# Finer first transfers, two full units first, one more weight slot and plain tile order in the last V unit, in an eight-core hybrid layer kernel

## The chip, the cores and the metric

The kernel runs on the 8 cores of one Trainium2 chip as one program; the cores share no data. The metric is device microseconds of the slowest core. A core has a matrix engine (PE), a vector engine (DVE), a scalar engine (ACT), a general engine (POOL) and a queue engine (SP), with 16 DMA engines behind the queues.

## The reference

One layer of a hybrid model: softmax attention with two maps per head and a state-space mixer read the same normed input; their outputs are joined, projected, and followed by an MLP and a gated embedding. 512 prompt rows and 8 sample rows with a paged cache.

```
u = rmsnorm(h, g_mix)
q, k, v, z, xbc, dt = split(u @ w_in)
o_attn = rmsnorm(diff_attention(q, k, v, lam), w_subln) * 0.8
x, B, C = silu(causal_conv(xbc));  y = ssd(x, dt, a, B, C)
o_ssm = grouped_rmsnorm((y + d_skip * x) * silu(z)) * w_ssm_norm
h = h + concat(o_attn, o_ssm) @ w_out
h = h + square(relu(rmsnorm(h, g_ffn) @ w_up)) @ w_down
h = h + rmsnorm(p @ w_ple) * sigmoid(h @ w_ple_gate)
y = rmsnorm(h, g_final)
```

For the samples the past keys and values come from 16 cache pages of 128 rows each.

## The kernel before, in words

Every core holds 64 prompt rows of its own and one sample row, and reads all weights. All weights stand in memory as **units** of 128 x 2048 numbers (1 MB), in the order of the list `UNITS`; there are 206 of them, counted here from 0. Each unit goes through the same steps: SP loads it into a *raw slot*; ACT copies it rounded to the matrix engine's fast format (`wh`, line 520, the "hi" part); DVE subtracts that from the raw unit, in place (`wl`, line 793, the "lo" part); PE multiplies with hi and lo. `hi_upto` and `lo_upto` say how far ACT and DVE go ahead of PE; `AHEAD` gives the unit for each step. `unit_done` counts the units that PE has finished.

**First part, units 0 to 43.** The full units X, B, K and V multiply all 516 columns of the normed input `uhl`, which is itself a hi and a lo part: 64 matrix instructions with the hi weights (line 1319), 32 with the lo weights (line 1338). The own units Q, Z and C produce only the core's rows (lines 1367 and 1371, 8 and 4 instructions). The order is X0, Q0, Q1, X1, Q2, Q3, X2 and so on, then C, B, K and V. In this part there are 4 raw slots (0 to 3) and 3 hi slots (4 to 6). At the very start ACT and DVE also make `uhl` from `x` (lines 528 and 801), 16 tiles of 128 rows, and the squares of `x`: ACT squares four tiles at a time (line 540), DVE adds them up (line 808), PE sums over the partitions (line 1304, inside X1), ACT and DVE make `rstd` (lines 552 and 830), and only then can the first full unit be read from PSUM (line 857).

**Second part, units 44 to 205.** PLE (2 units), OUT (16), UP (64), DN (64), GT (16), each with 12 or, for the whole unit, 8 + 4 matrix instructions on the core's rows. `uhl` is dead by then, and slots 7 to 12 lie in its memory. A slot there comes free when the tiles of `uhl` under it have been used for the last time, by unit V7, the last of the first part: `last_full_unit` (line 1351) goes through V7 tile by tile and counts `tiles_dead`. It takes tiles 11 to 15 first and counts them as one, since `mix`, the stationary operand of OUT, is written over them; then tiles 0 to 10. There are 8 raw slots and 5 hi slots in this part (`RAW_LATER`, `HI_LATER`).

SP issues all loads of units in order; before each it waits until the unit that last used the slot is done (`BEFORE`), or until the tiles are dead (`wait_dead`). So the order of the work is written out by hand: each engine runs one fixed list, and waits on counters. The names that the change touches:

```
RAW_LATER = [V_RAW[4], V_RAW[5], V_HI[5], V_RAW[6], 7, 8, 9, V_RAW[7]]
HI_LATER = [V_HI[6], 10, V_HI[7], 11, 12]
AHEAD = [n + (1 if k in ("QZ", "C", "K", "V") or (k == "Vlo" and t >= 6) else 2) for n, (k, t) in ...]
LATE = KT // 2
```

From tile `LATE` on, X0's lo products are made together with its hi products. POOL gathers the cache pages with indirect transfers (line 1233) into four page buffers.

Of the kernel before, what the change touches and what calls it, by code (L numbers as in the profile page):

```python
# [1784 lines left out]
```

## Time and profile before

| | us |
|---|---|
| median of 3 runs | 984.42 |
| lowest, highest | 984.33, 1037.5 |
| span of the profiled execution, slowest core | 975.3 |
| PE busy | 907.8 (93%) |
| DVE busy | 719.9 (74%) |
| ACT busy | 510.0 (52%) |
| POOL busy | 124.6 (13%) |
| bytes moved | 242.30 MB, mean 248 GB/s |

The span runs from the first to the last instruction of the slowest core; it is 9.1 us shorter than the median of the runs, which counts the launch too. In the page's 40 slices of 24.4 us the DMA engines are at 9 tenths in the first slice, at 3 to 7 tenths through the middle, and at 9 tenths or more from the 20th slice to the 39th. A line of the chain of waits says which work the end was waiting for at that time; a share of busy time alone doesn't.

### The profile page before, as it was taken

The numbers are of one execution on the slowest core, as the hardware profiler recorded it, in microseconds if no ns is written. First come the engines' busy times: TensorE is split into PE (matmuls) and PEld (weight loads), VectorE is DVE, ScalarE is ACT, GpSimd is POOL, SyncE is SP. The second block draws the span as 40 slices with busy tenths as digits, with TensorE's granted clock in tenths as the row PEclk, the third lists the DMA queues.
The fourth block names the chain that finished last, engine by engine and source line by source line (L and its number), as shares of the span: only waits on it lengthen the run. The fifth ranks groups of instructions, "written<-read, shape, count | busy, mean of one in ns | idle before, by whom it ended". The sixth has DMA issues, their size and how long they took to land.

```text
span 975.3 us, 14605 instructions; the slowest of 8 cores (969.0 to 975.3 us)
## 1 busy us (share of the span) xinstructions
PE 907.8 (93%) x5329; PEld 663.4 (68%) x5329; DVE 719.9 (74%) x628; ACT 510.0 (52%) x448; POOL 124.6 (13%) x111
## 2 busy tenths in 40 slices
PE   2799999999999979999999999999999999999995
PEld 2688889899799979998655655555554545545453
DVE  4977565466458975787799998787877777777784
ACT  4734443434111323322877877777766666666673
POOL 0011011122236820542000030000000000000000
PEclk9999999999999989999999999999999999999998
DMA  9744564534456643567899999999999999999990
GB/s 284 237 130 130 171 201 147 173 99 99 87 171 199 205 161 82 153 233 248 261 327 342 344 332 343 343 346 332 343 340 345 334 340 344 340 336 342 344 317 31
DMA packets 41445, 242.30 MB, mean 248 GB/s; under 512 B 8992, under 2 KB 9504, under 8 KB 14624
## 3 DMA queue, kind: packets, MB, share of 16 engines
q1 hardware_dynamic: 30528, 220.45, 68.3%
q0 software_dynamic: 4608, 16.78, 5.7%
q10 hardware_dynamic: 6240, 4.14, 1.5%
q8 instruction: 44, 0.72, 0.3%
q14 instruction: 25, 0.20, 0.1%
HBM read 239.19 MB, written 2.17 MB: 247 GB/s over the span
## 4 chain that ended last, share of the span: by engine, by line
PE 47%; DMA 27%; DVE 12%; issue 7%; ACT 6%; POOL 2%; SPq 0%; DVEq 0%; ACTq 0%; POOLq 0%
DMA raw<-in_w 26%; PE ps L1367 13%; PE ps L1319 13%; PE ps L1371 8%; PE ps L1338 7%; DVE wl L793 5%; ACT wh L520 4%; DMA page<-in_cache_k,pidx 1%; PE ps L1413 1%; DVE sc L996 1%; PE ps L1593 1%; PE ps L1583 1%; DVE page L995 1%; POOL xtok L1229 1%; DVE vsum L1057 1%
## 5 line engine op out<-in xcount | busy, mean ns | idle before, releaser
L793 DVE TENSOR_TENSOR wl<-raw,wh 128x2048 fp32r<-128x2048 f32 x207 | 481.0, 2331 | 114.6 <-ACT wh L520 113.6
L520 ACT ACTIVATE wh<-raw 128x2048 fp32r<-128x2048 f32 x207 | 392.2, 1905 | 125.3 <-DMA raw<-in_w 120.3
L1319 PE MATMUL ps<-uhl,wh 128*128 128x258 f32 x1600 | 207.0, 290 | 21.9 <-ACT wh L520 16.4
L1319 PEld LDWEIGHTS ps<-uhl,wh 128*128 128x128 f32 x1600 | 200.4, 194 | 28.7 <-issue 27.9
L1367 PE MATMUL ps<-wh,u 128*65 128x512 f32 x640 | 161.8, 394 | 1.2 <-ACT wh L520 0.7
L1367 PEld LDWEIGHTS ps<-wh,u 128*65 128x65 f32 x640 | 84.3, 136 | 59.3 <-issue 4.2
L1338 PE MATMUL ps<-uhl,wl 128*128 128x258 f32 x784 | 100.8, 286 | 2.0 <-DVE wl L793 2.0
L1338 PEld LDWEIGHTS ps<-uhl,wl 128*128 128x128 f32 x784 | 97.3, 192 | 2.7 <-issue 2.6
L1367 PE MATMUL ps<-wh,hid 128*65 128x512 f32 x384 | 96.7, 394 | 1.1 <-ACT wh L520 0.9
L1371 PE MATMUL ps<-wl,u 128*65 128x512 f32 x320 | 87.7, 395 | 5.1 <-DVE wl L793 4.8
L1367 PEld LDWEIGHTS ps<-wh,hid 128*65 128x65 f32 x384 | 51.0, 135 | 40.3 <-issue 6.6
L1371 PEld LDWEIGHTS ps<-wl,u 128*65 128x65 f32 x320 | 41.8, 135 | 40.6 <-issue 13.9
L1367 PE MATMUL ps<-wh,mix 128*65 128x512 f32 x256 | 64.9, 395 | 0.4 <-ACT wh L520 0.4
L1371 PE MATMUL ps<-wl,hid 128*65 128x512 f32 x192 | 53.2, 399 | 7.0 <-DVE wl L793 6.1
L1284 POOL TENSOR_TENSOR et<-et,ry 128x396 f32<-128x396 f32 x1 | 0.9, 949 | 394.0 <-DVE ry L1168 394.0
L1367 PEld LDWEIGHTS ps<-wh,mix 128*65 128x65 f32 x256 | 33.9, 136 | 23.5 <-issue 0.9
L1371 PEld LDWEIGHTS ps<-wl,hid 128*65 128x65 f32 x192 | 22.9, 135 | 35.2 <-issue 24.7
L568 ACT ACTIVATE cs<-xr,vec 128x512 f32<-128x512 f32 x10 | 8.2, 819 | 63.4 <-DVE xr L857 43.2
L1367 PE MATMUL ps<-wh,uhl 128*65 128x512 f32 (+1 forms) x160 | 36.8, 374 | 1.5 <-ACT wh L520 1.5
L1371 PE MATMUL ps<-wl,mix 128*65 128x512 f32 x128 | 35.0, 395 | 0.8 <-DVE wl L793 0.6
L857 DVE TENSOR_TENSOR xr<-ps,rstd 128x516 f32<-128x516 f32 x18 | 12.4, 691 | 30.8 <-PE ps L1338 30.6
L877 DVE SCALAR_TENSOR_TENSOR cs<-xr,vec,cs 128x512 f32<-128x512 f32 x30 | 22.6, 752 | 12.5 <-ACT cs L568 10.4
(310 smaller groups left out, 761.9 us busy)
## 6 DMA issues: line engine op xcount, KB each, us to landing
raw<-in_w SPq DMA_DIRECT2D x205, 1024.0 KB, 17.8
xt<-in_x SPq DMA_DIRECT2D x4, 1032.0 KB, 15.5
raw<-in_w SPq DMA_DIRECT2D x2, 512.0 KB, 17.3
tab<-in_tables ACTq DMA_DIRECT2D x1, 651.0 KB, 10.3
ht<-in_x ACTq DMA_DIRECT2D x1, 528.0 KB, 6.7
st<-in_state ACTq DMA_DIRECT2D x1, 512.0 KB, 3.7
out_ssm_p<-xdd ACTq DMA_DIRECT2D x1, 512.0 KB, 2.9
out_ssm_s<-st ACTq DMA_DIRECT2D x1, 512.0 KB, 3.2
```

What stands on the lines that cost most here:

```text
L520: A(wh[HSLOT[w]][:, part_], raw[SLOT[w]][:, part_], ACT.Copy).then_inc(hi_done, 1)
L793: tt(wl[SLOT[w]][:, part_], raw[SLOT[w]][:, part_], wh[HSLOT[w]][:, part_].bitcast(F32), ALU.subtract).then_inc(lo_done, 1)
L857: tt(pair(dst, TH), ps[:, bank_pair(f):bank_pair(f) + 2, 0:TH], pair(rstd, TH), ALU.mult)\
L877: ins = stt(cs[n % 2], xr[n % 2][:, i:i + SEQ], cw[:, n, i:i + 1], cs[n % 2], ALU.mult, ALU.add)
L995: step(tt(page[b], page[b], qbc, ALU.mult))
L996: dve.tensor_reduce(sc[:, p], page[b].rearrange("p (h n) -> p h n", n=DK), AX, ALU.add)\
L1057: ins = stt(vsum[:, cols], page[p % 4][:, cols], ws[:, p, h:h + 1], vsum[:, cols], ALU.mult, ALU.add)
L1229: tt(heads(xtok[:, c]), heads(xtok[:, c]), bc2(wfac[:, c], HD), ALU.mult).then_inc(xdd_pool, 1)
L1319: mm(ps[:, bank_pair(f) + i, 0:TH], block_of(w, k, False), uhl[:, k, part_, i * TH:(i + 1) * TH], start=k == 0 and part_ == 0, stop=False)
L1338: last = mm(ps[:, bank_pair(f) + i, 0:TH], block_of(w, k, True), uhl[:, k, 0, i * TH:(i + 1) * TH], start=False, stop=k == (LATE if w == 0 ...
L1367: mm(acc, stationary_of(rows[q], part_), moving_of(q, False), start=first and q == 0 and part_ == 0, stop=False)
L1371: last = mm(acc, stationary_of(rows[q], 0), moving_of(q, True), start=False, stop=final and q == len(rows) - 1)
```

## The change

It has four pieces.

1. **Transfers at the start.** `x` comes in 8 pieces of two tiles in place of 4 of four. Unit 0 comes in two halves, placed among them. The 16 columns of `g_mix`, which ACT and DVE need for the first tile, are a small tensor of their own, loaded first; the rest of the vectors, and the tables, the page list, `w_dt` and `p`, are issued by ACT after all tiles of `uhl`. ACT does one tiny activation before any data is needed.
2. **Order at the start.** X1 becomes unit 1, ahead of Q0 and Q1. `sum_of_squares` moves from the middle of X1 to between Q0 and Q1. DVE adds up squares with three elementwise additions in place of four reductions. `LATE` is 4 in place of 8.
3. **Slots of the second part.** A slot 13 is added, with memory of its own that is taken from the scratch of POOL's transfers (`dynamic_dma_scratch_size=4096`). There are now 10 raw slots and 4 hi slots. Slot 13 is the first of them, for unit 44.
4. **V7.** Its tiles are taken in order 0 to 15, each counted alone. `mix` is written after V7 is done. ACT and DVE split unit 45 one step earlier, before the step's other work.

Semaphores are merged here and there without another order or wait, and are left out below.

```diff
+UNITS[1:4] = [("X", 1)] + UNITS[1:3]
-RAW_LATER = [V_RAW[4], V_RAW[5], V_HI[5], V_RAW[6], 7, 8, 9, V_RAW[7]]
-HI_LATER = [V_HI[6], 10, V_HI[7], 11, 12]
+SPARE = 13
+RAW_LATER = [SPARE, V_RAW[4], V_RAW[5], V_HI[5], V_RAW[6], 7, 8, 9, 10, V_RAW[7]]
+HI_LATER = [V_HI[6], 11, 12, V_HI[7]]
-DEAD_AT = {i: min(((i - N_FIRST + 1) * SLOT_BYTES - 1) // TILE_BYTES + 1, OWN_TILES[0])
-           for i in range(N_FIRST, N_SLOTS)}
+DEAD_AT = {i: ((i - N_FIRST + 1) * SLOT_BYTES - 1) // TILE_BYTES + 1 for i in range(N_FIRST, N_SLOTS)}
-AHEAD = [n + (1 if k in ("QZ", "C", "K", "V") or (k == "Vlo" and t >= 6) else 2) for n, (k, t) in zip(UNITS_BY, ORDER)]
+AHEAD = [n + (1 if k in ("QZ", "C", "K", "V") or (k, t) == ("Vlo", 6) else 2) for n, (k, t) in zip(UNITS_BY, ORDER)]
...
+            sp.dma_start(gmix, d["g_mix"]).then_inc(g_in, 16)
+            for c in range(KT // 2):
+                sp.dma_start(xt[:, 2 * c:2 * c + 2], d["x"][:, 2 * c:2 * c + 2]).then_inc(x_in[c], 16)
+                if c in (0, 3):
+                    part_ = halves(0)[c // 3]
+                    sp.dma_start(raw[SLOT[0]][:, part_], d["w"][0][:, part_])\
...
+            act.wait_ge(init, 1)
+            step(A(md[:, 0:1], epsc[:, 0:1], ACT.Copy))
+            act.wait_ge(g_in, 16)
+            for c in range(KT // 2):
                 act.wait_ge(x_in[c], 16)
+                for k in range(2 * c, 2 * c + 2):
+                    A(uhl[:, k, 0], xt[:, k], ACT.Copy, scale=gmix[:, k:k + 1]).then_inc(u_hi, 1)
+                if c in (0, 3):
+                    split_hi(0, c // 3)
+            emitted[0] = 1
+            act.dma_start(vec, d["vectors"]).then_inc(vec_in, 16)
+            act.dma_start(tab, d["tables"]).then_inc(tab_in, 16)
...
                 if s == S_TWO - 1:
-                    act.wait_ge(tiles_dead, 1)
+                    act.wait_ge(unit_done, W_V7 + 1)
                     A(mix[:, XT:KT, 0], yt, ACT.Copy).then_inc(mixs_hi, 1)
...
+            dve.wait_ge(x_sq, 2)
+            tt(part, sqs[0], sqs[1], ALU.add).then_inc(x_red, 1)
+            lo_upto(3)
+            for c in range(2, 4):
                 dve.wait_ge(x_sq, c + 1)
-                dve.tensor_reduce(part[:, c], sqs[c % 2].rearrange("p k n -> p n k"), AX, ALU.add).then_inc(x_red, 1)
+                dve.wait_ge(x_red, c - 1)
+                tt(part, part, sqs[c % 2], ALU.add).then_inc(x_red, 1)
...
-            LATE = KT // 2
+            LATE = 4
...
+                if (kind, t) == ("X", 1):
+                    own_unit(STEP_UNITS[1][0])
+                    sum_of_squares()
+                    own_unit(STEP_UNITS[1][1])
+                elif kind in ("X", "B") or s == 1:
+                    u = ("X", 1) if s == 1 else (kind, t)
+                    full_hi(u)
+                    full_lo(u)
...
-    nc = bass.Bass("TRN2", target_bir_lowering=False)
+    nc = bass.Bass("TRN2", target_bir_lowering=False, dynamic_dma_scratch_size=4096)
```

How the lists of instructions stand, at three places. First PE, at the end of unit X0 and after it; `part` is the sum of squares, `wh` and `wl` carry slot numbers. Before:

```order
L1338 MATMUL ps<-uhl_43,wl0_52 128x258 x16
L1367 MATMUL ps<-wh5_61,uhl_43 65x512 x8
L1371 MATMUL ps<-wl1_53,uhl_43 65x512 x4
L1367 MATMUL ps<-wh6_62,uhl_43 65x512 x8
L1371 MATMUL ps<-wl2_54,uhl_43 65x512 x4
L1319 MATMUL ps<-uhl_43,wh4_60 128x258 x36
L1304 MATMUL ps<-part_91,ones_113 128x258 x8
L1319 MATMUL ps<-uhl_43,wh4_60 128x258 x28
L1338 MATMUL ps<-uhl_43,wl3_55 128x258 x32
```

and in the change:

```order
L1362 MATMUL ps<-uhl_43,wl0_54 128x258 x8
L1345 MATMUL ps<-uhl_43,wh5_65 128x258 x64
L1362 MATMUL ps<-uhl_43,wl1_55 128x258 x32
L1387 MATMUL ps<-wh6_66,uhl_43 65x512 x8
L1391 MATMUL ps<-wl2_56,uhl_43 65x512 x4
L1328 MATMUL ps<-part_94,ones_116 128x258 x8
L1387 MATMUL ps<-wh4_64,uhl_43 65x512 x8
L1391 MATMUL ps<-wl3_57,uhl_43 65x512 x4
```

X1 (64 + 32) stands ahead of Q0 and Q1 (8 + 4 each), the sum of squares between those two; slot 1, which Q0 left after 12 short instructions, is now left by X1 after 96.

Second, SP's loads from unit 43 on, before:

```order
L493 DMA raw3_47<-in_w 128x2048
L493 DMA raw0_44<-in_w 128x2048
L493 DMA raw1_45<-in_w 128x2048
L493 DMA raw6_48<-in_w 128x2048
L493 DMA raw2_46<-in_w 128x2048
L493 DMA raw7_49<-in_w 128x2048
L493 DMA raw8_50<-in_w 128x2048
L493 DMA raw9_51<-in_w 128x2048
L493 DMA raw3_47<-in_w 128x2048
L493 DMA raw0_44<-in_w 128x2048
```

and in the change:

```order
L502 DMA raw3_47<-in_w 128x2048
L502 DMA raw13_53<-in_w 128x2048
L502 DMA raw0_44<-in_w 128x2048
L502 DMA raw1_45<-in_w 128x2048
L502 DMA raw6_48<-in_w 128x2048
L502 DMA raw2_46<-in_w 128x2048
L502 DMA raw7_49<-in_w 128x2048
L502 DMA raw8_50<-in_w 128x2048
L502 DMA raw9_51<-in_w 128x2048
L502 DMA raw10_52<-in_w 128x2048
L502 DMA raw3_47<-in_w 128x2048
L502 DMA raw13_53<-in_w 128x2048
```

Between the two loads of slot 3 there are ten loads with 9 other slots used, where there were eight with 7.

Third, DVE around the end of V7 (`xr1` is V7 read from PSUM, `vsum` the sum of the cache's values, `mix` the lo part of OUT's operand), before:

```order
L793 TENSOR_TENSOR wl0_52<-raw0_44,wh4_60 128x2048
L1049 TENSOR_TENSOR vsum_110<-vsum_110,page1_83 128x1024
L1057 SCALAR_TENSOR_TENSOR vsum_110<-page2_84,ws_171,vsum_110 128x128 x8
L1083 COPY xo_116<-ps 128x64
L838 TENSOR_TENSOR mix_66<-yt_115,mix_66 128x8x66
L857 TENSOR_TENSOR xr1_93<-ps,rstd_107 128x516
L1049 TENSOR_TENSOR vsum_110<-vsum_110,page3_85 128x1024
L1083 COPY xo_116<-ps 128x64
L793 TENSOR_TENSOR wl1_53<-raw1_45,wh10_63 128x2048
```

and in the change:

```order
L806 TENSOR_TENSOR wl13_63<-raw13_53,wh4_64 128x2048
L1073 TENSOR_TENSOR vsum_113<-vsum_113,page1_86 128x1024
L1081 SCALAR_TENSOR_TENSOR vsum_113<-page2_87,ws_175,vsum_113 128x128 x8
L1107 COPY xo_120<-ps 128x64
L806 TENSOR_TENSOR wl0_54<-raw0_44,wh11_67 128x2048
L862 TENSOR_TENSOR mix_69<-yt_119,mix_69 128x8x66
L881 TENSOR_TENSOR xr1_96<-ps,rstd_110 128x516
L1073 TENSOR_TENSOR vsum_113<-vsum_113,page3_88 128x1024
L1107 COPY xo_120<-ps 128x64
```

The lo part of unit 45 moved from behind the reading of V7 to ahead of it.

## Rows read from the trace of the kernel before

**Rows 1.** Windows: length, busy us of PE, PEld, DVE, ACT, POOL (count), clock, DMA share, GB/s.
```profile
0.00:10.00 10.00, 0.00 (x0) 0.00 (x0) 0.00 (x0) 0.71 (x1) 0.55 (x7) 1.00 0.79 227
10.00:20.00 10.00, 4.78 (x28) 4.81 (x29) 5.78 (x9) 8.08 (x11) 0.00 (x0) 1.00 0.98 321
100.00:200.00 100.00, 100.00 (x730) 87.72 (x729) 55.72 (x45) 41.08 (x35) 8.53 (x15) 1.00 0.55 169
700.00:800.00 100.00, 94.71 (x400) 50.69 (x399) 76.63 (x40) 64.00 (x41) 0.00 (x0) 1.00 1.00 341
```
**Rows 2.** Chain of waits, 640 to 700 us: start, length, what the end waited for.
```profile
649.33 19.54 DMA raw<-in_w
668.96 1.93 ACT wh L520
670.97 2.30 DVE wl L793
```
**Rows 3.** Tile raw, 640 to 930 us: loads of units (ns, first and last start); landing.
```profile
L493 SPq DMA_DIRECT2D raw<-in_w x93: 327/328/328, 640.8 to 927.3; - x93
DMA to landing us min/median/max: 17.9/19.2/20.3
```
**Rows 4.** Tile raw, 577 to 612 us: the same.
```profile
L493 SPq DMA_DIRECT2D raw<-in_w x12: 327/328/328, 580.4 to 611.6; - x12
```
**Rows 5.** Instructions in order, 9 to 77 us: start, length, operation, [idle before it].
```profile
9.29 1.28 ACT L528 ACT_TABLE_LOAD   x1 [9.29 <-DMA vec<-in_vectors]
15.22 5.49 PE L1319 MATMUL ps<-uhl,wh 128*128 128x258 f32 x32 [15.22 <-ACT wh L520]
41.44 1.25 PE L1371 MATMUL ps<-wl,uhl 128*65 128x512 f32 x4 [4.46 <-DVE wl L793]
48.70 6.68 DVE L793 TENSOR_TENSOR wl<-raw,wh 128x2048 fp32r<-128x2048 f32 x3
58.99 3.38 DVE L830 RECIPROCAL rstd<-rstd 128x516 f32<-128x516 f32 x1 [0.53 <-ACT rstd L552]
66.17 7.94 PE L1319 MATMUL ps<-uhl,wh 128*128 128x258 f32 x64 [0.78 <-ACT wh L520]
76.08 5.61 PE L1338 MATMUL ps<-uhl,wl 128*128 128x258 f32 x32 [1.96 <-DVE wl L793]
```
**Rows 6.** Window just after PE's idle time ahead of 41.44 us, columns as in Rows 1.
```profile
43.00:46.00 3.00, 2.94 (x15) 2.97 (x16) 3.00 (x2) 3.00 (x2) 0.00 (x0) 0.55 0.77 235
```
**Rows 7.** Tile raw, the one load issued at 42.8 us: its time to landing.
```profile
DMA to landing us min/median/max: 5.2/5.2/5.2
```
**Rows 8.** Page, DMA issues: operands, queue, kind, count, KB each, us to landing.
```profile
raw<-in_w SPq DMA_DIRECT2D x2, 512.0 KB, 17.3
tab<-in_tables ACTq DMA_DIRECT2D x1, 651.0 KB, 10.3
```
**Rows 9.** SP's loads of units 48, 51 and 52, in order: start, length.
```profile
452.19 0.33 SPq L493 DMA_DIRECT2D raw<-in_w  x1
459.96 0.33 SPq L493 DMA_DIRECT2D raw<-in_w  x1
467.14 0.33 SPq L493 DMA_DIRECT2D raw<-in_w  x1
```
**Rows 10.** Windows around the end of V7, columns as in Rows 1.
```profile
444.00:467.00 23.00, 21.20 (x163) 19.33 (x162) 14.82 (x31) 7.44 (x12) 3.54 (x2) 1.00 0.79 284
467.00:484.00 17.00, 16.21 (x94) 11.00 (x93) 13.50 (x9) 15.15 (x17) 0.98 (x2) 1.00 0.88 244
```
**Rows 11.** Instructions in order, 461 to 465 us, columns as in Rows 5.
```profile
461.19 0.70 DVE L857 TENSOR_TENSOR xr<-ps,rstd 128x516 f32<-128x516 f32 x1
464.04 1.17 PE L1367 MATMUL ps<-wh,phl 128*65 128x512 f32 x4
```
**Rows 12.** Line 1233, gathers of pages: ns min/median/max, first and last start; landing.
```profile
L1233 POOL DMA_INDIRECT page<-in_cache_k,pidx x16: 937/1174/2859, 261.1 to 335.7; - x16
DMA to landing us min/median/max: 4.1/5.7/9.1
```

More of the change, by code:

```diff
@@ L502, in _, with split_hi @@
             step = Chain(act, act_step)
-            act.dma_start(vec, d["vectors"]).then_inc(vec_in, 16)
             emitted = [0]
+            def split_hi(w, i):
+                if i == 0:
+                    act.wait_ge(landed[SLOT[w]], 16 * LANDING[w])
+                elif w:
+                    act.wait_ge(end_landed, 16)
+                else:
+                    act.wait_ge(start_landed, 16)
+                part_ = halves(w)[i]
+                A(wh[HSLOT[w]][:, part_], raw[SLOT[w]][:, part_], ACT.Copy).then_inc(hi_done, 1)
             def hi_upto(n):
@@ L514, in hi_upto @@
                         wait_dead(act, HSLOT[w])
-                    for i, part_ in enumerate(halves(w)):
-                        if i:
-                            act.wait_ge(end_landed, 16)
-                        else:
-                            act.wait_ge(landed[SLOT[w]], 16 * LANDING[w])
-                        A(wh[HSLOT[w]][:, part_], raw[SLOT[w]][:, part_], ACT.Copy).then_inc(hi_done, 1)
+                    for i in range(len(halves(w))):
+                        split_hi(w, i)
@@ L521, in hi_upto @@
                     emitted[0] = w + 1
-            act.wait_ge(vec_in, 16)
-            for c in range(4):
+            act.wait_ge(init, 1)
+            step(A(md[:, 0:1], epsc[:, 0:1], ACT.Copy))
+            act.wait_ge(g_in, 16)
+            for c in range(KT // 2):
                 act.wait_ge(x_in[c], 16)
-                for k in range(4 * c, 4 * c + 4):
-                    A(uhl[:, k, 0], xt[:, k], ACT.Copy, scale=V["g_mix"][:, k:k + 1]).then_inc(u_hi, 1)
-                if c == 0:
-                    hi_upto(1)
-                if c == 2:
-                    act.dma_start(tab, d["tables"]).then_inc(tab_in, 16)
-                    act.dma_start(ptab, d["pages"]).then_inc(pt_in, 16)
-                    act.dma_start(wdt, d["w_dt"]).then_inc(wdt_in, 16)
-                    act.dma_start(pin, d["p"]).then_inc(p_in, 16)
@@ L785, in _, with split_lo @@
             emitted = [0]
+            def split_lo(w, i):
+                part_ = halves(w)[i]
+                dve.wait_ge(hi_done, pieces(w, i))
+                tt(wl[SLOT[w]][:, part_], raw[SLOT[w]][:, part_], wh[HSLOT[w]][:, part_].bitcast(F32),
+                   ALU.subtract).then_inc(lo_done, 1)
             def lo_upto(n):
@@ L1332, in full_lo @@
                 w, f = W[u], FULL[u]
-                pe.wait_ge(lo_done, w + 1)
+                pe.wait_ge(lo_done, pieces(w, len(halves(w)) - 1))
                 for k in range(KT):
@@ L1346, in last_full_unit @@
                 wait_read(pe, f - 2)
[L1347 removed]
+                pe.wait_ge(lo_done, pieces(w, 0))
                 for k in tiles:
```

167 lines of the change are left out of this document (79 added, 88 removed).

## The prediction

> **What bounds the kernel now.** I read the stages first. In the middle stages PE never pauses while the DMA engines are half idle; from 700 to 800 us it is the other way round, DMA at 1.00 and 341 GB/s, PE with gaps [rows 1]. The chain of waits agrees: it runs through the load of a unit (19.54 us from issue to landing), ACT's hi part, DVE's lo part [rows 2]. Loads follow each other there at (927.3 - 640.8) / 92 = 3.11 us, which is 1.05 MB at 337 GB/s, and a load takes 19.2 us, so some six stand in line [rows 3]. A little earlier, from 577 to 612 us, the loads are issued at (611.6 - 580.4) / 11 = 2.84 us each, since a slot comes free at PE's pace [rows 4]. So there are three stages: a start that waits for data, a long stretch to the end of V7 (460 us) that PE mostly paces, and a second part that is paced by DMA for good once PE has used up its lead, shortly before 640 us. The end then is: when the DMA queue becomes full for good, plus the bytes still to come at that moment. Two things can be won: that moment comes earlier, or fewer bytes are left at it. PE's or DVE's work in the last 300 us is free.
>
> **The start.** PE begins at 15.22 us: ACT waits until 9.29 us for the vectors, which carry g_mix, and then loads its table for 1.28 us [rows 5]. Both go: g_mix is 8 KB, and the table load has no data to wait for. But PE's first instruction is no term of the sum, since X0 can't end before x is there. x and unit 0 are 5.28 MB. 2.27 MB come in the first 10 us and 321 GB/s after that [rows 1], so they are in at 10 + 3.01 / 0.321 = 19.4 us, and X1, now the next unit, at 22.6 us. ACT has its last tile done about 1.3 us after x, then issues five DMAs (estimated to 22.1 us), squares four tiles (2064 columns, I take the 1.93 of a hi part [rows 2]) and only then splits X1: 24.0 to 26.0 us. X0 is over by 23, so PE idles some 3 us, and starts X1 at 26.0.
>
> X1 is 96 instructions. At 7.94 / 64 = 0.124 us each [rows 5] this is 11.9 us. After an idle time of 4.46 us [rows 5] the clock granted was 0.55 over 3 us, at the lower level of 1.2 GHz, and PE did 15 instructions in them instead of 24 [rows 6]; I add 1.4 us for the like. X1 ends at 39.3 us.
>
> What follows decides the start, and is the price of the new order: unit 5 (Q3) uses slot 1, which X1 now holds to its end. Its load, issued at 39.3, lands after 5.2 us [rows 7], at 44.5; hi 1.93 and lo 2.30 [rows 2] with their hand-overs end at 48.9. Before, DVE ended the same lo part at 48.70 + 6.68 = 55.4 us, being kept by the four reductions [rows 5]. Three additions cost what a lo part costs, 3 x 2.3 = 6.9 us, and fit ahead of 39 us. Behind unit 5's lo part everything stands in the old order (the small splits, lambda, the root, the 3.38 us reciprocal at 58.99, reading X0, the split of X2, X2 at 66.17 [rows 5]), so X2 starts 6.5 us earlier, at 59.7. The sum of squares, now after Q0, is over by 46 us and isn't late. PE is idle for about 5 us before X2, so I expect the lower clock at X2's beginning. Before, PE idled 1.96 us inside X2, and its 32 lo instructions took 5.61 us where 32 at full clock take 4.0 [rows 5]; the slow stretch now falls under that same wait for DVE. That is 1.6 us more. **Term 1: 6.5 + 1.6 = 8.1 us.** From X2 to V7 nothing is changed; the stretch moves as a whole, and its cover (gathers, small loads) is tied to the same steps.
>
> Bounds of term 1. ACT's five transfers (1.1 MB) go beside X1's. The 651 KB of tables took 10.3 us before beside unit loads [rows 8]; if all 1.1 MB came ahead of X1, it would be 3.3 us later: 4.8. If the clock stays up at X1, 1.4 more: 9.5. The page "DMA: Bandwidth & Descriptors" of the Trainium skill (Queues, rings and completion order) says that a DMA engine takes turns between queues packet by packet. By that rule the small packets of ACT's queue cost X1 less than their share, and I stay near the upper bound.
>
> Smaller transfers: x pieces are 516 KB in place of 1032. The two 512 KB halves of the last unit took 17.3 us to land in the full queue, no more than whole units [rows 8]. In a queue that is never empty I cost them at nothing; SP's own 0.33 us for a load [rows 9], times 6 more, is hidden behind the 19 us of data. What it costs if that cover is gone is a rival below.
>
> **The second part.** Before, at the end of V7 (459.96) SP issued unit 51 [rows 9]. Slot 52 only came free when PE had finished PLE0, at 467.14, and then the queue was empty: from 444 to 467 DMA was busy 0.79 [rows 10]. In the change, unit 44 goes into the spare slot some units before V7, without a wait. Slots 7 to 10 need 2, 4, 6 and 8 tiles of V7, without the five own tiles ahead of them; a tile is 6 instructions, 6 x 0.124 = 0.74 us, so slot 7, loaded at 452.19 before [rows 9], is loaded 3.7 us earlier, and unit 53 goes out at V7's end. Six loads in 20 us fit at 3.11 each. When PLE0 is done, two more units are on the chip than before (10 raw slots for 8), and every later load n + 2 leaves when load n did. Two units fewer remain: 2 x 3.11 = 6.2 us. The price is in the handover. DVE's lo part of unit 45, 2.30 us, now stands ahead of reading V7 [rows 11], on which ACT's copy, the last attention products and PLE0 at 464.04 wait. Unit 45 was not late before, so its earlier split buys PE nothing: PE is 2.3 us later at PLE0, and so are the slots. DMA is not full then, 0.88 from 467 to 484 us [rows 10], so this delay counts. **Term 2: 6.2 - 2.3 = 3.9 us**, with bounds 0 (PE hands over still later) and 6.2 (the delay is made up by 484 us, as ACT has one split less there).
>
> PE's lead grows by 6.2 us, used up at 3.11 - 2.84 = 0.27 us a unit in 23 units more [rows 3, 4]; over 70 units are then left, so DMA still sets the end. Four hi slots in place of five: hi part n waits for unit n - 4. Hi, lo and PE's last four instructions take 1.93 + 2.30 + 1.1 us [rows 2, 5], 5.4 us, against 4 x 2.84; free. mix is written after V7 instead of 3 us before; OUT needs it 12 us later; free.
>
> **Sum.** 8.1 + 3.9 = 12.0 us off the span of 975.3 us gives 963.3; the median of the runs shown, 984.42, lies 9.1 us above that span, and with the same 9.1 the forecast is **972.4 us**, 1.2% faster.
>
> **Rivals.**
> - *Only the start pays.* The handover or a slower PE takes all of term 2: 984.4 - 8.1 = 976.3. For it: DVE and ACT are already busy 13.5 and 15.2 of 17 us there [rows 10]. Against: a slot more can't be taken back once DMA is full.
> - *More than forecast.* Both terms at their upper bounds, 9.5 + 6.2: 968.7, or a little below if the clock helps again.
> - *Small transfers pay for themselves.* Each of the 6 further transfers ahead of X1 adds its own dead time to the queue. The nearest row for a dead time is a lone load, 5.2 us for what takes 3.11 in line, so 2.1 each [rows 3, 7]: 12.6 us at the start against 8.1, or 984.4 + 12.6 - 12.0 = 985.0. Against: DMA is 0.98 busy from 10 to 20 us with several transfers in line [rows 1]. The same page of the Trainium skill (Anatomy of one DMA, Bandwidth) gives 2.0 us fixed per transfer and advises 1 MiB and more, which speaks for this rival.
> - *Slower: the gathers lose their ring.* Their scratch is 4096 bytes a partition now. If it held fewer than two gathers, POOL would have to wait for each one's landing: 1.2 + 5.7 = 6.9 us a page, where the K pages follow at (335.7 - 261.1) / 15 = 5.0 [rows 12]. That is 28 us over the K pages, which are on PE's path in that stage, and some 9 for the V pages: 972.4 + 37 = 1009. It decides only from that point; with room for four gathers nothing changes. 
>
> **How the numbers follow.** Forecast 0.55; only the start 0.15; more than forecast 0.18; small transfers 0.07; gathers 0.04; the rest 0.01. The range must hold 8 in 10: it leaves out the last two rivals and the edges of the others, 965 to 981. 2% (19.7 us) is about what a measurement of this kernel can tell from no change. Faster by more than that needs 964.7, below the upper bounds of both terms: 0.05. Slower by more, only with the gathers: 0.04. Same: 0.91.
>
> **What would show it.** The reciprocal of rstd near 52.5 us instead of 58.99, X2 near 59.7, and DVE waiting for unit 5 before it; if the reciprocal comes after 55, term 1 is wrong. V7 over near 452 us. PLE0 6.4 us after V7's end, where it was 464.04 - 459.96 = 4.1; if it is 4.1 again, term 2 is 6.2. DMA busy at least 0.9 in the 20 us before V7 ends. Loads at 3.11 us in the later stages; at another rate the whole sum fails, as 150 units times a difference of 0.02 us is 3 us. K pages still 5.0 us apart.

## The result, and the profile after

| | before | with the change |
|---|---|---|
| median of 15 runs, us | 985.47 | 978.59 |
| ratio of undisturbed runs | 1 | 0.9939, 95% interval 0.9926 to 0.9952 |
| spans of the profiled execution, us | 969.0 to 975.3 | 968.9 to 975.6 |
| granted TensorE clock, mean of a core | 0.983 to 0.987 | 0.979 to 0.985 |

The kernel is faster by 0.61%, 6.0 us, half of the 12.0 us forecast. (Some executions, of either kernel, show a whole die at a lower clock and take some per cent longer; the ratios use the other, undisturbed ones alone, the medians of this table all.) One execution can't show 6 us: the profiled spans of the two kernels are alike, while three profiled executions of the changed kernel had longest spans of 975.6, 968.9 and 971.1 us.

Windows of the changed kernel, core 1, in the columns of [rows 1]:
```profile
0.00:10.00 10.00, 0.00 (x0) 0.00 (x0) 1.42 (x2) 2.83 (x4) 0.55 (x7) 1.00 0.72 157
10.00:20.00 10.00, 6.93 (x29) 6.43 (x30) 6.38 (x9) 7.26 (x10) 0.00 (x0) 1.00 0.98 310
100.00:200.00 100.00, 100.00 (x731) 87.90 (x729) 55.11 (x44) 41.07 (x35) 8.44 (x15) 1.00 0.53 169
700.00:800.00 100.00, 94.42 (x396) 50.26 (x396) 75.55 (x39) 63.94 (x41) 0.00 (x0) 1.00 1.00 338
```
The stages are the same three. In the first 10 us DMA moves 157 GB/s where it moved 227 [rows 1]: data comes later, not earlier. Core 1 is an extreme case, though: over the eight cores the means are 170 and 213 GB/s, and 0.24 MB of the old 2.13 MB were the vectors, which the change loads later. Two places need a closer look.

**The start.** SP's queue, instructions in order (start, length, operation, count), core 1:
```profile
2.45 3.87 SPq L491 DMA_DIRECT2D xt<-in_x  x3
6.37 1.44 SPq L494 DMA_DIRECT2D raw<-in_w  x1
7.85 3.56 SPq L491 DMA_DIRECT2D xt<-in_x  x4
11.45 18.43 SPq L502 DMA_DIRECT2D raw<-in_w  x4
```
And ACT, DVE and PE on the same core, with the idle time before and its releaser in brackets:
```profile
25.09 0.73 ACT L544 ACTIVATE uhl<-xt,gmix 128x516 fp32r<-128x516 f32 x1 [1.40 <-DMA xt<-in_x]
29.63 1.89 ACT L523 ACTIVATE wh<-raw 128x2048 fp32r<-128x2048 f32 x1
31.66 9.43 PE L1345 MATMUL ps<-uhl,wh 128*128 128x258 f32 x64 [2.19 <-ACT wh L523]
51.35 1.92 ACT L523 ACTIVATE wh<-raw 128x2048 fp32r<-128x2048 f32 x1 [4.01 <-DMA raw<-in_w]
53.37 2.29 DVE L806 TENSOR_TENSOR wl<-raw,wh 128x2048 fp32r<-128x2048 f32 x1 [3.23 <-ACT wh L523]
59.30 3.38 DVE L854 RECIPROCAL rstd<-rstd 128x516 f32<-128x516 f32 x1 [0.53 <-ACT rstd L567]
66.47 9.57 PE L1345 MATMUL ps<-uhl,wh 128*128 128x258 f32 x64 [6.96 <-ACT wh L523]
```
x is all there at 25.1 us and X1's hi part starts at 29.6. ACT then waits 4.01 us for unit 5. On this core the reciprocal starts at 59.30 and X2 at 66.47, 0.3 us later than before [rows 5]; the mean over the cores is 0.8 us earlier (table below). Meanwhile DMA stands still, since unit 5 waits for X1's slot:
```profile
40.00:45.00 5.00, 5.00 (x43) 4.91 (x42) 4.89 (x3) 1.79 (x1) 0.00 (x0) 1.00 0.00 0
```

**The handover** from V7 to the second part. Between V7 and PLE0, the first unit of the second part, DVE reads V7 from PSUM (`xr`), ACT copies `wt`, and PE makes the last attention products from it (`wt,vtok`); PLE0 is `wh,phl`. Core 0 of the kernel before, in order. V7 ends at 462.46, when SP issues its next load:
```profile
462.46 11.83 SPq L493 DMA_DIRECT2D raw<-in_w  x3
462.63 0.70 DVE L857 TENSOR_TENSOR xr<-ps,rstd 128x516 f32<-128x516 f32 x1 [0.50 <-PE ps L1351]
464.20 1.08 PE L1562 MATMUL ps<-wt,vtok 128*128 128x64 f32 x8 [0.98 <-ACT wt L680]
465.47 1.17 PE L1367 MATMUL ps<-wh,phl 128*65 128x512 f32 x4
```
Core 0 of the changed kernel, where V7 ends at 458.43:
```profile
457.39 2.29 DVE L806 TENSOR_TENSOR wl<-raw,wh 128x2048 fp32r<-128x2048 f32 x1
458.43 11.22 SPq L502 DMA_DIRECT2D raw<-in_w  x2
458.45 0.65 ACT L575 ACTIVATE mix<-yt 128x528 fp32r<-128x528 f32 x1 [1.22 <-PE ps L1375]
459.59 0.70 DVE L862 TENSOR_TENSOR mix<-yt,mix 128x528 fp32r<-128x528 f32 x1
460.21 0.69 DVE L881 TENSOR_TENSOR xr<-ps,rstd 128x516 f32<-128x516 f32 x1
461.77 1.89 PE L1587 MATMUL ps<-wt,vtok 128*128 128x64 f32 x8 [2.58 <-ACT wt L695]
464.17 2.06 PE L1387 MATMUL ps<-wh,phl 128*65 128x512 f32 x4
```
Ahead of the reading of V7 (xr) stand two things now: unit 45's lo part, which ends at 459.68, and the lo part of mix, which can't start before mix's copy on ACT is done, at 459.10; that copy waits for V7's end. The reading starts 1.78 us after V7's end in place of 0.17, and PE stands for 2.58 us in place of 0.98. What follows runs slower, 1.89 us for what took 1.08. The windows that begin 3.5 us after V7's end, before and after:
```profile
465.96:472.96 7.00, 7.00 (x44) 5.26 (x43) 4.56 (x3) 6.53 (x6) 0.99 (x2) 1.00 0.96 363
```
```profile
461.93:468.93 7.00, 7.00 (x24) 4.92 (x25) 2.06 (x3) 4.28 (x3) 0.00 (x0) 0.52 0.65 238
```
The granted clock is 0.52, the lower level of 1.2 GHz, over 7 us: 24 matmuls instead of 44, and DMA falls to 0.65 busy, as slots come free late. The page "TensorE: Matmul & The Clock Gate" (What's actually happening) of the Trainium skill says that an idle array is clocked at half rate and activity releases it; the windows agree, 0.52 after 2.58 us of standing and 1.00 after 0.98.

### The profile page after: what moved, and what is told of

Its sections match the earlier page's. It is cut to its first block, busy times and chain, and to the rows that moved or that the text cites. A ratio compares the mean times of both kernels' runs of the same rounds, so it can differ in the third digit from the quotient of the medians.

```text
span 975.6 us, 14626 instructions; the slowest of 8 cores (968.9 to 975.6 us)
## 1 busy us (share of the span) xinstructions
PE 910.7 (93%) x5329; PEld 668.0 (68%) x5329; DVE 712.9 (73%) x628; ACT 510.2 (52%) x450; POOL 126.8 (13%) x111
## 4 chain that ended last, share of the span: by engine, by line
PE 54%; DMA 24%; DVE 8%; issue 7%; ACT 4%; POOL 1%; SPq 1%; ACTq 0%; DVEq 0%; POOLq 0%
DMA raw<-in_w 22%; PE ps L1387 16%; PE ps L1345 15%; PE ps L1391 9%; PE ps L1362 7%; DVE wl L806 3%; ACT wh L523 3%; DMA xt<-in_x 1%; DMA page<-in_cache_k,pidx 1%; PE ps L1438 1%; PE ps L1587 1%; PE ps L1618 1%; PE ps L1608 1%; DVE vsum L1081 1%; PE ps L1677 1%
## 5 line engine op out<-in xcount | busy, mean ns | idle before, releaser
L806 DVE TENSOR_TENSOR wl<-raw,wh 128x2048 fp32r<-128x2048 f32 (+1 forms) x208 | 479.8, 2314 | 128.9 <-ACT wh L523 127.7
L523 ACT ACTIVATE wh<-raw 128x2048 fp32r<-128x2048 f32 (+1 forms) x208 | 391.8, 1895 | 126.8 <-DMA raw<-in_w 115.2
L1345 PE MATMUL ps<-uhl,wh 128*128 128x258 f32 x1600 | 211.6, 293 | 25.6 <-ACT wh L523 20.8
L1345 PEld LDWEIGHTS ps<-uhl,wh 128*128 128x128 f32 x1600 | 204.5, 197 | 32.3 <-issue 31.5
L1362 PE MATMUL ps<-uhl,wl 128*128 128x258 f32 x776 | 98.2, 284 | 0.0
L1362 PEld LDWEIGHTS ps<-uhl,wl 128*128 128x128 f32 x776 | 94.8, 189 | 0.5 <-issue 0.5
L1391 PEld LDWEIGHTS ps<-wl,u 128*65 128x65 f32 x320 | 42.4, 135 | 37.3 <-issue 9.1
L1387 PEld LDWEIGHTS ps<-wh,mix 128*65 128x65 f32 x256 | 33.9, 136 | 24.1 <-issue 2.0
L1391 PEld LDWEIGHTS ps<-wl,hid 128*65 128x65 f32 x192 | 22.6, 135 | 37.1 <-issue 27.5
L740 ACT ACTIVATE tok<-ps 65x512 f32<-65x512 f32 x32 | 18.6, 587 | 30.0 <-PE ps L1391 26.3
```

Source lines behind the costliest of these rows:

```text
L523: A(wh[HSLOT[w]][:, part_], raw[SLOT[w]][:, part_], ACT.Copy).then_inc(hi_done, 1)
L740: A(tok[g % 2][OWNED], ps[OWNED, g % 4], ACT.Copy).then_inc(tok_cp, 1)
L806: tt(wl[SLOT[w]][:, part_], raw[SLOT[w]][:, part_], wh[HSLOT[w]][:, part_].bitcast(F32), ALU.subtract).then_inc(lo_done, 1)
L1345: mm(ps[:, bank_pair(f) + i, 0:TH], block_of(w, k, False), uhl[:, k, part_, i * TH:(i + 1) * TH], start=k == 0 and part_ == 0, stop=False)
L1362: last = mm(ps[:, bank_pair(f) + i, 0:TH], block_of(w, k, True), uhl[:, k, 0, i * TH:(i + 1) * TH], start=False, stop=k == (LATE if w == 0 ...
L1387: mm(acc, stationary_of(rows[q], part_), moving_of(q, False), start=first and q == 0 and part_ == 0, stop=False)
```

## The experiments

The table has means over the eight cores of each profiled execution (for unit 60 over the cores whose trace tells its landing, four in before, six in e1 and e2, eight in the others): when DVE's reciprocal of rstd starts; V7's end (the issue of the load that waits for it); how long after it PLE0's first matmul comes, unit 44 (PLE0) is over, and the 61st load (unit 60, counted from 0) has landed; and the moment of that landing. The ratio is to the kernel before on the same chip.

| run | reciprocal | V7 ends | PLE0 | unit 44 over | unit 60 | at | ratio, interval |
|---|---|---|---|---|---|---|---|
| before | 58.95 | 459.80 | 3.15 | 6.24 | 42.98 | 502.8 | 1 |
| e1 before | 58.93 | 460.13 | 3.15 | 6.23 | 43.12 | 503.3 | 0.9967 (0.9914-1.0020) |
| e2 start alone | 56.50 | 456.65 | 3.14 | 6.23 | 42.50 | 499.2 | 0.9956 (0.9922-0.9991) |
| e3 slot alone | 59.02 | 463.41 | 5.62 | 10.27 | 40.99 | 504.4 | 0.9955 (0.9883-1.0027) |
| the change | 58.15 | 458.19 | 5.74 | 10.38 | 41.18 | 499.4 | 0.9939 (0.9926-0.9952) |
| e4 the change | 56.60 | 456.74 | 5.66 | 10.29 | 40.38 | 497.1 | 0.9932 (0.9901-0.9963) |
| e5 unit 45 late | 56.70 | 456.98 | 5.59 | 10.18 | 40.42 | 497.4 | 0.9918 (0.9892-0.9944) |
| e6 unit 5 spare | 53.59 | 453.90 | 5.41 | 9.52 | 40.09 | 494.0 | 0.9891 (0.9851-0.9931) |
| e7 = e5 + e6 | 54.82 | 455.59 | 5.08 | 9.49 | 39.65 | 495.2 | 0.9892 (0.9851-0.9932) |
| e8 large x | 55.80 | 456.15 | 5.85 | 10.40 | 40.71 | 496.9 | 0.9915 (0.9888-0.9943) |
| e9 mix late | 58.94 | 459.91 | 5.04 | 9.19 | 39.84 | 499.8 | 0.9951 (0.9926-0.9975) |
| e10 = e6 + e9 | 54.49 | 455.09 | 5.83 | 9.82 | 40.06 | 495.2 | 0.9906 (0.9876-0.9936) |
| e11 = e5 + e6 + e9 | 54.71 | 455.53 | 3.01 | 6.11 | 37.04 | 492.6 | 0.9901 (0.9868-0.9933) |
| e12 = e3 + e9 | 59.53 | 460.57 | 4.95 | 9.03 | 39.56 | 500.1 | 0.9980 (0.9957-1.0003) |
| e13 the change | 57.04 | 457.48 | 5.97 | 10.50 | 40.66 | 498.1 | 0.9904 (0.9865-0.9944) |
| e14 = e5 + e9 | 57.17 | 457.29 | 3.95 | 7.39 | 37.35 | 494.6 | 0.9890 (0.9825-0.9955) |
| e15 = e6 | 54.12 | 454.77 | 5.86 | 10.16 | 40.34 | 495.1 | 0.9892 (0.9839-0.9944) |
| e16 = e11 | 53.61 | 453.83 | 3.28 | 6.63 | 37.19 | 491.0 | 0.9864 (0.9815-0.9912) |

Runs e1 to e4, e5 to e8, e9 to e12 and e13 to e16 shared a chip each.

**The halves of the change.** e1 and e4 are the two kernels unchanged. e2 has the change's start with the slots as before; e3 the slots with the start as before (two small semaphores are merged in it):
```diff
-RAW_LATER = [SPARE, V_RAW[4], V_RAW[5], V_HI[5], V_RAW[6], 7, 8, 9, 10, V_RAW[7]]
-HI_LATER = [V_HI[6], 11, 12, V_HI[7]]
+RAW_LATER = [V_RAW[4], V_RAW[5], V_HI[5], V_RAW[6], 7, 8, 9, V_RAW[7]]
+HI_LATER = [V_HI[6], 10, V_HI[7], 11, 12]
```
(e2, with OWN_TILES, LAST_TILES, DEAD_AT, AHEAD and the gathers' scratch of the kernel before; e3 has these as changed, and the kernel before otherwise.)

> The kernel before, unchanged, for a second profile of it and for the noise of a ratio. Both theories expect a ratio of 1.000 within 0.002. What it tells apart: whether the profiled execution of before (975.3 us span) was short for this kernel. If the median of some 985 us is what its spans usually give, the span of this profile is 980 to 986, its X2 starts near 66 us and V7 ends near 460 us as before, and the difference lies in the rate of loads behind it; if the span is 975 again, some 9 us lie outside the span.

> Only the start of the change (fine transfers, X1 first, additions for reductions), with the old slots and V7 order. Theory A (the start gives almost nothing, since x lands no earlier and unit 5 waits for X1's slot): 0.5 to 2 us faster than before, ratio 0.998 to 1.000; rstd's reciprocal starts near 58 us. Theory B (the start gives 6 us or more by the timed runs and the two profiles only hide it): ratio 0.993 or less.

> Only the slots and V7's order of the change, with the old start. Theory A (the gain is the extra slot's): 4 to 6 us faster than before, ratio 0.994 to 0.996, loads from unit 60 on some 4 us earlier than before at the same end of V7. Theory B (the slot gives nothing, since the rate of loads falls with more of them in line): ratio 0.998 or more.

> The changed kernel again, for a second profile. Ratio 0.992 to 0.996 by both theories. If loads in the last 300 us follow at 3.13 us again and at 3.10 in the second profile of before, the rate is lower with ten slots; if the two overlap, it varies from run to run.

The kernel before against itself gives 0.9967 with an interval of +-0.5%, so a single ratio can't settle 2 us; the traces can. With the start alone unit 60 lands 3.8 us earlier than in before (mean of its two executions, 503.0), and 3.3 of that are there at V7's end: the theory that the start gives almost nothing fell. The slot alone shows its full price at the handover (PLE0 5.62, unit 44 over at 10.27) and brings unit 60 forward by 2.1 us behind V7. Its V7 ended late, at 463.41, so the moment 504.4 says little.

**What holds PE up at the handover?** My first theory was DVE's lo part of unit 45. e5 splits that unit one step later, behind the reading of V7, as before. (The expectations say "two steps ahead" for this edit; it is less ahead, `n + 1` in place of `n + 2`.)
```diff
-AHEAD = [n + (1 if k in ("QZ", "C", "K", "V") or (k, t) == ("Vlo", 6) else 2) for n, (k, t) in zip(UNITS_BY, ORDER)]
+AHEAD = [n + (1 if k in ("QZ", "C", "K", "V") or (k == "Vlo" and t >= 6) else 2) for n, (k, t) in zip(UNITS_BY, ORDER)]
```

> The change, but unit 45 is split two steps ahead again, as in the kernel before, so DVE's reading of V7 comes right behind PE. Theory H (the handover is the slot's price, by DVE's order and then the clock): PLE0 starts about 3.2 us after V7's end as before (with the change 5.7), unit 44 is over 6.2 us after it (with the change 10.3), the clock of the cores is about 0.986 again, unit 60 has landed near 37 us after V7's end (with the change 40.4 to 41.2, before 43.0), and the time is 3 to 4 us under that of the change: ratio to before about 0.989 to 0.990. Theory N (the handover doesn't matter, since DMA is the bound by then): PLE0 is earlier, unit 60 lands when it did with the change, ratio as with the change, 0.993. Theory L (the late lo part of unit 45 now holds PE up in unit 45): the gain at PLE0 is lost again by the end of unit 48.

PLE0 stayed at 5.59, where the theory wanted 3.2: **the theory fell**. Core 0 of e5, V7's end at 458.95:
```profile
458.97 0.65 ACT L575 ACTIVATE mix<-yt 128x528 fp32r<-128x528 f32 x1 [3.02 <-PE ps L1375]
459.71 0.71 DVE L862 TENSOR_TENSOR mix<-yt,mix 128x528 fp32r<-128x528 f32 x1 [1.71 <-ACT mix L575]
460.34 0.69 DVE L881 TENSOR_TENSOR xr<-ps,rstd 128x516 f32<-128x516 f32 x1
461.90 1.94 PE L1587 MATMUL ps<-wt,vtok 128*128 128x64 f32 x8 [2.19 <-ACT wt L695]
```
DVE now idles 1.71 us for mix. So the writing of mix holds the reading of V7 up by itself. e9 keeps unit 45 as changed and moves the two mix instructions behind the reading of V7 and the copy of wt:
```diff
             def side(s):
...
-                if s == S_TWO - 1:
-                    act.wait_ge(z_vec, Z_N)
-                    act.wait_ge(unit_done, W_V7 + 1)
-                    A(mix[:, XT:KT, 0], yt, ACT.Copy).then_inc(mixs_hi, 1)
...
+                if s == S_TWO - 1:
+                    act.wait_ge(z_vec, Z_N)
+                    act.wait_ge(unit_done, W_V7 + 1)
+                    A(mix[:, XT:KT, 0], yt, ACT.Copy).then_inc(mixs_hi, 1)
                 if s == S_V + 2:
```
(on DVE likewise, at the end of side.)

> The change, but the copy of yt into mix (ACT, 0.65 us) and its lo part (DVE, 0.71 us), which the change waits with until V7 is over and which so stand ahead of DVE's reading of V7, come behind that reading and behind ACT's copy of wt. Theory M (these two are the handover's price, not DVE's lo part of unit 45): DVE reads V7 0.2 to 0.6 us after V7's end in place of 1.8, PE waits 1.0 to 1.4 us for ACT's copy of wt in place of 2.2 to 2.6, its clock stays up, PLE0 starts 3.2 to 3.6 us after V7's end (with the change 5.7) and unit 44 is over after 6.3 to 6.9 (with the change 10.3). If that moment counts in the end, unit 60 lands some 3.5 us earlier behind V7's end and the ratio to before is near 0.989 to 0.990; if DMA makes the delay up anyway, unit 60 lands at 40.4 as with the change and the ratio stays at 0.993. Theory D (the lo part of unit 45 still stands ahead): PLE0 is 5.0 us or more after V7's end.

Core 0 of e9, V7's end at 456.66:
```profile
455.63 2.28 DVE L806 TENSOR_TENSOR wl<-raw,wh 128x2048 fp32r<-128x2048 f32 x1
457.83 0.69 DVE L877 TENSOR_TENSOR xr<-ps,rstd 128x516 f32<-128x516 f32 x1
459.40 1.94 PE L1587 MATMUL ps<-wt,vtok 128*128 128x64 f32 x8 [1.97 <-ACT wt L690]
```
Now the lo part alone holds the reading up, to 1.17 us after V7's end, and PE stands 1.97 us; the 7 us that begin 3.5 us after V7's end still have a clock of 0.57 (0.55 in e5). Mix alone (e5) makes it 1.39, both together 1.78, for they overlap. Each hid the other; theory M alone was wrong, as was my first. Three runs have both gone:

> As the run before, and unit 45 is split two steps ahead again, as in the kernel before. With DVE free at V7's end its reading of V7 starts 0.2 us after it, and PLE0 3.2 us after it. Against the run before this moves PLE0 by 0 to 0.4 us: the time is the same within 1 us. If the lo part of unit 45 matters after all, PLE0 is over 1 us earlier than in the run before.

> The change with both covers off DVE's and ACT's path at the handover: mix behind the reading of V7, and unit 45 split two steps ahead. Theory T (either of the two holds PE up while the other is gone, only both together free it): PLE0 3.0 to 3.2 us after V7's end, unit 44 over after 6.1 to 6.2, unit 60 landed at 37.0 to 37.5 (40.4 to 41.2 with the change), and 3 to 4 us less time than the change: 0.990. If the rest of the second part gives it back: unit 60 as said, unit 200 and the time as the change's.

PLE0 comes 3.01 us after V7's end on all eight cores of e11, on five of e14 and on seven of e16. Core 0 of e16, V7's end at 455.57:
```profile
455.74 0.70 DVE L878 TENSOR_TENSOR xr<-ps,rstd 128x516 f32<-128x516 f32 x1 [1.11 <-PE ps L1376]
457.31 1.08 PE L1588 MATMUL ps<-wt,vtok 128*128 128x64 f32 x8 [0.98 <-ACT wt L691]
458.58 1.17 PE L1388 MATMUL ps<-wh,phl 128*65 128x512 f32 x4
457.69 0.71 DVE L1124 TENSOR_TENSOR mix<-yt,mix 128x528 fp32r<-128x528 f32 x1
```
```profile
459.07:466.07 7.00, 7.00 (x44) 5.26 (x43) 4.57 (x3) 6.50 (x6) 0.99 (x2) 1.00 1.00 334
```
The clock stays at 1.00 and DMA at 1.00. On the other four cores of e14 and e16 a third thing stands ahead, the sum of the cache's values on DVE. Core 2 of e14, where V7 ends at 457.18:
```profile
456.93 2.19 DVE L1077 SCALAR_TENSOR_TENSOR vsum<-page,ws,vsum 128x128 f32<-128x128 f32 x8 [0.17 <-DVE vsum L1069]
459.17 0.69 DVE L877 TENSOR_TENSOR xr<-ps,rstd 128x516 f32<-128x516 f32 x1
```
It ends 0.6 to 2.0 us after V7 on these four, and PLE0 comes 4.5 to 6.9 us after V7's end. Core 1 of before has it too (PLE0 4.08), and core 7 of the change (8.86), which lifts the change's mean. Neither mend touches it, and why it is late on some cores was not tried. Behind V7's end unit 60 lands at 37.0 to 37.4 us instead of 40.4 to 41.2. The last two of the set:

> The change with both edits: mix behind the reading of V7, and unit 5 in the idle slot at the start. The start's part alone measured 0.9891 against 0.992 to 0.993 of the change. If the handover counts, they add up: 0.986 to 0.987, 6 to 7 us under the change; if it doesn't: 0.989 to 0.990.

> The kernel before with the slot's part of the change alone (one slot more, V7 in plain order, unit 45 split one step ahead), and mix behind the reading of V7. It leaves the start as before. Theory M, with the handover counting: the slot's whole 6.2 us or nearly so, ratio 0.993 to 0.995, unit 60 lands near 37 us after V7's end. With the handover made up by DMA anyway: as the slot's part alone, where unit 60 landed at 41.0, 2 us under before: ratio 0.9975.

e10 against e11 has those 3 us at unit 60 (40.06 and 37.04) and the same measured time, 0.9906 and 0.9901: their intervals of +-0.3% are as wide as the effect. e12's ratio of 0.998 is a smaller gain than theory M wanted (0.993 to 0.995), and its interval takes in no gain at all; the lo part was still ahead, with PLE0 at 4.95.

**What holds the start up?** e6 puts unit 5 in the fourteenth slot, which is idle until the second part:
```diff
 SLOT, HSLOT = ring(RAW_FIRST, RAW_LATER), ring(HI_FIRST, HI_LATER)
+SLOT[5] = SPARE
```

> The change, but unit 5 loads into the idle fourteenth slot at the start, so it doesn't wait for X1's end; its hi part still waits for Q0's end in its hi slot. Theory S (the late landing of unit 5, 51.3 us, holds up all that follows at the start): unit 5 lands by about 42 us, ACT no longer waits 4 us for it, the reciprocal of rstd starts 3 to 4 us earlier (58.15 and 56.6 in the runs of the change), and V7 ends about 3 us earlier; ratio about 0.990. Rival (something else is late next, the hi slot or PE's own units X1, Q0, Q1 at half clock): the reciprocal moves by less than 1.5 us and the ratio stays at 0.993.

> The two edits together: unit 5 in the idle slot, and unit 45 split two steps ahead again. If both theories (S at the start, H at the handover) hold, they add up, since one moves V7's end and the other what comes behind it: about 6 to 7 us under the change, ratio 0.986 to 0.987. If only one holds: 0.989 to 0.990. If neither: 0.993.

The reciprocal moved 3.0 us against e4, and V7's end 2.8; e15 against e13, on one chip, gives 2.9 and 2.7: **theory S held**. The rival's hi slot is what is late next, but only by 0.5 us. Core 1 of e16, which has the same line:
```profile
44.26 1.91 ACT L524 ACTIVATE wh<-raw 128x2048 fp32r<-128x2048 f32 x1 [0.53 <-PE ps L1392]
44.24 4.49 DVE L807 TENSOR_TENSOR wl<-raw,wh 128x2048 fp32r<-128x2048 f32 x2 [1.10 <-ACT wh L524]
52.34 3.38 DVE L855 RECIPROCAL rstd<-rstd 128x516 f32<-128x516 f32 x1 [0.53 <-ACT rstd L568]
```
Unit 5's hi part no longer waits for data, but 0.53 us for Q0's end. e7 was to add what e5 was thought to bring, which was nothing.

e8 asks whether the small transfers are to blame for x coming late:
```diff
-            for c in range(KT // 2):
-                sp.dma_start(xt[:, 2 * c:2 * c + 2], d["x"][:, 2 * c:2 * c + 2]).then_inc(x_in[c], 16)
-                if c in (0, 3):
+            for c in range(4):
+                sp.dma_start(xt[:, 4 * c:4 * c + 4], d["x"][:, 4 * c:4 * c + 4]).then_inc(x_in[c], 16)
+                if c < 2:
```

> The change, but x comes in 4 transfers of 1032 KB again, with unit 0's halves behind the first and the second. Theory I (a transfer costs SP or the queue over 1 us to set going at the start, so that 9 small ones ahead of X1 fall behind): the last tile of x is split 1 to 2 us earlier (24.8 to 25.6 us in the runs of the change), X1's load is issued by about 8 us (11.4 with the change) and lands 1 to 2 us earlier, and the reciprocal of rstd moves by as much; PE's first matmul is no earlier, or later. Rival (the queue's data rate alone sets it, the size is free): x and X1 come as with the change within 0.5 us, and the ratio stays at 0.993.

Tile xt on core 1, ACT's splits (ns min/median/max, first and last start), of the change and of e8:
```profile
L544 ACT ACTIVATE uhl<-xt,gmix x16: 710/722/730, 7.6 to 25.7; 128x516 fp32r<-128x516 f32 x16
```
```profile
L544 ACT ACTIVATE uhl<-xt,gmix x16: 709/712/725, 8.1 to 25.9; 128x516 fp32r<-128x516 f32 x16
```
SP has its issues done sooner (X1's load at 5.41 us in place of 10.69, means over the cores), but the last tile of x is no earlier on this core. Theory I, which wanted 1 to 2 us, fell; when SP issues them was not the limit. Against e5, on the same chip, x's last piece lands 0.3 us earlier (means 23.1 and 23.4) and the reciprocal starts 0.9 us earlier, inside the 56.6 to 58.2 of the change's own executions. PE's first matmul is about 1 us later with large pieces, and costs nothing by it.

**The square.** The change, each mend alone, and both, on one chip:

> The change itself, a third time, as the foot of a square of four: with or without the start's mend, with or without the handover's. It should stand at 0.993 to 0.995 of before, PLE0 5.7 us after V7's end, the reciprocal of rstd at 56.5 to 58.2 us.

> The change with unit 5 in the idle slot at the start. Theory S: the reciprocal near 54, V7's end 3 us earlier than the change's on the same chip, and 3 us less time: 0.990. If the start's gain is lost behind V7: no difference in time.

> Both mends. If each counts in full they add to 6 to 7 us under the change: 0.986 to 0.987. If the gains of the two overlap or are lost in the last 300 us: 0.990, as each alone.

Medians of the undisturbed runs are 971.9 (e13), 968.4 (e14), 968.7 (e15) and 965.5 us (e16): 3.5 us for the handover, 3.2 for the start, 6.4 for both, so they add. By the intervals to before alone the single mends can't be told from the change; that each counts rests on the traces, and on the runs of this chip. The slowest of e16's six, 968.67, is under the fastest of the thirteen of e13, 969.27, and so are e15's five undisturbed ones (967.74 to 968.96). For the handover alone the times are weaker: e14 has four undisturbed runs, 966.57 to 970.73, and on the other chip e11 gained nothing on e10 that could be measured. With both mends the kernel beats both given ones: 0.9864 (0.9815 to 0.9912), a median of 965.5 us where before has 977.9 on that chip, undisturbed runs both times.

## Why the prediction was wrong, step by step

**Term 1, forecast 8.1 us, measured 1.8 to 3.2** (V7's end, the change's three executions against the 460.0 of before's two). The failed step is "so they are in at 19.4 us, and X1, now the next unit, at 22.6". x was there at 25.1, X1's split began at 29.63 instead of 24.0. Two things went wrong in it.
- It took the first 10 us over from before, where 0.24 of the 2.27 MB were the vectors and not x. The change moved 1.57 MB on core 1, which makes 10 + (5.28 - 1.57) / 0.310 = 22.0 us. Of the means over the cores, 2.13 and 1.70 MB, the vectors explain 0.24 and the size of the transfers about 0.10 (e8 against e5, 1.86 and 1.76 MB); the rest stays open.
- It took a queue for a line in which each transfer lands before the next. At 25.1 us 1.57 + 3.10 + 5.09 x 0.311 = 6.25 MB had moved, 1.0 MB more than x and unit 0, and ACT issued its first transfer only at 25.14: part of the next units, later in SP's own queue, came first. That is the other 3.1 us. The Trainium skill, "DMA: Bandwidth & Descriptors" (Why a DMA increments its semaphore by 16 and not by 1), says that a transfer is spread over up to 16 engines which finish independently; the trace agrees: the 16 completions of x's last piece on core 1 came from 21.6 to 25.0 us, fifteen of them by 23.9. It is not this core alone: as means over the eight cores x was complete at 24.1 us (23.4 and 23.6 in e4 and e13, 23.0 in before), when SP's queue had moved 6.05 MB. The kernel before shows it as well, and I had not looked. Its core 1:
```profile
23.58 2.59 ACT L528 ACTIVATE uhl<-xt,vec 128x516 fp32r<-128x516 f32 x4 [1.54 <-DMA xt<-in_x]
```
x's last piece was waited for until 23.6 us before; a forecast of 19.4 needed a reason to beat that row, and the 19.4 came from a quotient.

The steps behind it held in kind, only later and with some sizes off: X1 slowed by the clock (9.43 us for 64 matmuls, 1.5 over 7.94, forecast 1.4), X1's end as the moment at which unit 5 is issued (45.0, forecast 39.3), 3.6 us from unit 5's lo part to the reciprocal. Unit 5 took 6.3 us to land, forecast 5.2. The 6.5 us were the difference of 55.4 and 48.9; the lo part ended at 55.66, so on core 1 nothing was left. Of the 1.6 us for X2's clock 0.5 to 1.1 came: from the reciprocal to the issue of unit 10's load, which waits for a unit behind X2, 21.3 us passed in place of 21.8 and 22.4 in before's two executions (means).

**Term 2, forecast 3.9 us, measured 1.9 to 2.7** (unit 60 behind V7's end). The slot's 6.2 us are nearly all there: with both things out of the way e14 and e16 show 43.05 - 37.3 = 5.8. Mis-sized was the handover's price, 2.3. It is 4.1 at unit 44's end (10.38 in place of 6.24; e4, in which no core has the late sum of the cache, gives the same with 10.29), for two reasons. "mix is written after V7 instead of 3 us before; OUT needs it 12 us later; free" failed: who needs mix is late enough, but I asked only for its reader, not for who stands behind its writer. And the sum took PE's clock to stay up, while after the longer stand it fell on most cores, which turned 1.6 us of waiting into over 4. PLE0 at "6.4 us after V7's end" was near (5.7), partly by luck: the 4.1 that I started from was core 1's, where DVE was late before too; the other seven had 3.0.

**DMA busy ahead of V7's end**: yes, 0.95 in the stretch where [rows 10] had 0.79, and 0.90 in the 20 us up to V7's end on core 1:
```profile
444.00:467.00 23.00, 20.40 (x162) 19.13 (x161) 15.64 (x31) 8.26 (x12) 4.31 (x3) 1.00 0.95 306
```
**Loads later on**: from unit 60 to unit 200 one took 3.10, 3.11 and 3.14 us in the three executions of the change, 3.11 before; the spread of 0.04 x 140 = 5.6 us is as large as the gain, so single executions can't show it. More slots only lengthen the line: landing took 22.3/25.2/27.3 us where it was 19.2 [rows 3].

**The sum's foot.** The 9.1 us between span and median are not around the span: an execution with a span of 975.6 was timed at 977.11, 1.5 us more. By the same 1.5 the execution of before that is shown took 976.8 us, where the quickest of its 15 runs took 980.5: it was a quick one, perhaps on another chip, as medians of before go from 976.7 to 984.3 by chip. This cancels in a difference.

**Rivals.** *Only the start pays* lies nearest in time (976.3, where 984.42 less the measured 6.0 is 978.4), but not by its mechanism: the start gave 1.8 to 3.2 us and not 8.1, and the handover took 4.1 of the slot's 6.2, not all. *Small transfers pay for themselves* is out by e8 (the 2.0 us that the prediction names with it stand in the Trainium skill's page for transfers issued by the general engine, and these are SP's). *The gathers lose their ring* is out by K pages (335.2 - 261.8) / 15 = 4.9 us apart. *More than forecast* is out.

In all: forecast 12.0, measured 6.0. In e16 unit 60 lands 12.0 us earlier than before (491.0 and 503.0). That this is the forecast's sum is luck: V7's end gives 6.1 of it and not 8.1, what follows 5.9 and not 3.9, and x is complete at 23.2 us, not at 19.4; e16 only takes unit 5 off the slot that X1 holds.

## What to carry to other kernels

When a write is moved behind an event, ask who stands behind the writer on its engine, and when two things stand ahead of a critical instruction, take both away before judging either: each can hide the other. A forecast of when data lands is checked against the row in which the old kernel waited for the same data. And a slot that is reserved for a later stage can be used in the earlier ones.
